# One unit of the softmax sum per block moved from TensorE to VectorE

### Which function is being tuned?

```
s = jnp.concatenate(logits, axis=-1).astype(jnp.float32) * ATTN_SCALE
p = jax.nn.softmax(s, axis=-1).astype(v_all.dtype)
return jnp.einsum('bhqk,bkhv->bqhv', p, v_all)
...
y = jnp.concatenate([a_out, attn * jax.nn.silu(g_b)], axis=-1) @ w_o
return x + gate * y
```

### Which lines change?

`OFF` holds, for each block, how many of its last tiles TensorE sums with a matrix of ones in place of VectorE. It falls by one in blocks 0 to 6 and stays in block 7. For every tile that leaves it, TensorE makes two 128x512 bf16 matmuls fewer and VectorE makes one addition of 128x1024 more.

```diff
-OFF = [2, 3, 3, 2, 2, 2, 2, 2]
+OFF = [1, 2, 2, 1, 1, 1, 1, 2]
```

### Where does the old version spend its time?

The page is one execution under the profiler, slowest core; times in us unless marked ns, Lnnn a source line. Parts: engine busy times, 40 slices in busy tenths (PEclk is TensorE's granted clock), DMA queues, the critical chain, the costliest instruction groups (busy, mean ns, idle before and its releaser), DMA issues.

```text
span 585.7 us, 11883 instructions; the slowest of 8 cores (581.3 to 585.7 us)
## 1 busy us (share of the span) xinstructions
PE 515.5 (88%) x3722; PEld 253.3 (43%) x3754; DVE 404.9 (69%) x548; ACT 380.1 (65%) x613; POOL 72.6 (12%) x71
## 2 busy tenths in 40 slices
PE   0138877998999999999999999999999999999894
PEld 0133334543544544544444444444444444544442
DVE  2222576296556557545787899989879797987956
ACT  3105568776584595565666777768777786867655
POOL 1442510450060060151100000000000000000000
PEclk9999989999999999999999999999999999999999
DMA  8999995052113100007692226220302122140424
GB/s 241 328 328 262 289 272 174 1 119 53 20 24 121 19 1 2 2 0 112 105 242 84 73 52 201 73 73 39 142 4 99 48 73 73 46 163 11 144 73 180
DMA packets 20058, 63.90 MB, mean 109 GB/s; under 512 B 4512, under 2 KB 5408, under 8 KB 17952
## 3 DMA queue, kind: packets, MB, share of 16 engines
q1 hardware_dynamic: 15264, 57.11, 29.4%
q0 software_dynamic: 4736, 6.03, 7.6%
HBM read 58.29 MB, written 10.88 MB: 118 GB/s over the span
## 4 chain that ended last, share of the span: by engine, by line
PE 70%; DMA 10%; DVE 7%; ACT 5%; issue 5%; POOL 1%; SPq 1%; DVEq 0%; ACTq 0%; POOLq 0%
PE p_A L685 14%; PE p_A L484 11%; PE p_M L685 9%; PE p_O L685 9%; DMA s_sgb<-w_in_ga 5%; PE p_O L484 5%; PE p_A L493 4%; DMA s_sgb<-w_ada 4%; DVE s_accD L1548 3%; PE p_O L493 3%; ACT s_PT L1118 2%; PE p_O L786 1%; PE p_A L686 1%; PE p_M L537 1%; PE p_M L786 1%
## 5 line engine op out<-in xcount | busy, mean ns | idle before, releaser
L1118 ACT ACTIVATE s_PT<-p_A 128x1024 bf16<-128x1024 f32 x160 | 163.1, 1024 | 59.6 <-PE p_A L686 48.6
L1548 DVE TENSOR_TENSOR s_accD<-s_accD,s_PT 128x1024 f32<-128x1024 f32 x126 | 154.1, 1223 | 9.8 <-DVE s_accD L1544 0.5
L685 PE MATMUL p_A<-s_QpT,s_ckvT 64*128 64x512 bf16 x320 | 116.3, 376 | 2.9 <-ACT s_PT L1118 1.4
L686 PE MATMUL p_A<-s_QpT,s_ckvT 64*128 64x512 bf16 x320 | 116.7, 378 | 0.0
L685 PEld LDWEIGHTS p_A<-s_QpT,s_ckvT 64*128 64x128 bf16 x320 | 29.7, 93 | 59.2 <-issue 49.0
L685 PE MATMUL p_O<-s_PT,s_ckv_tok 64*128 64x512 bf16 x160 | 47.9, 376 | 0.8 <-DVE s_yres L1517 0.6
L686 PE MATMUL p_A<-s_QrR,s_KrT 64*128 64x512 bf16 x128 | 48.1, 376 | 0.0
L686 PE MATMUL p_O<-s_PT,s_ckv_tok 64*128 64x512 bf16 x160 | 48.0, 376 | 0.0
L685 PE MATMUL p_A<-s_QrR,s_KrT 64*128 64x512 bf16 x128 | 48.0, 375 | 0.0
L685 PE MATMUL p_M<-s_PT,s_ckv_tok 64*128 64x512 bf16 x156 | 46.7, 375 | 0.2
L686 PE MATMUL p_M<-s_PT,s_ckv_tok 64*128 64x512 bf16 x156 | 46.8, 376 | 0.0
(11 more groups left out here) (358 smaller groups left out, 1187.2 us busy)
## 6 DMA issues: line engine op xcount, KB each, us to landing
s_xres<-xs SPq DMA_DIRECT2D x15, 512.0 KB, 3.7
ys<-s_yres SPq DMA_DIRECT2D x12, 512.0 KB, 2.7
s_xin<-xs SPq DMA_DIRECT2D x8, 512.0 KB, 6.3
s_wo_st<-w_o SPq DMA_DIRECT2D x8, 512.0 KB, 4.4
s_xin<-xp SPq DMA_DIRECT2D x4, 512.0 KB, 8.5
s_QpT<-w_ada SPq DMA_DIRECT2D x2, 1024.0 KB, 10.6
s_aout<-w_ada SPq DMA_DIRECT2D x2, 1024.0 KB, 16.3
s_sgb<-w_ada SPq DMA_DIRECT2D x2, 1024.0 KB, 21.7
```

The lines of the kernel that those rows point to most:

```text
L685: pe.matmul(out_lo, lhsT=lhs_lo, rhs=rhs_lo, start=start, stop=stop, skip_group_check=True)
L686: return pe.matmul(out_hi, lhsT=lhs_hi, rhs=rhs_hi, start=start, stop=stop, skip_group_check=True)
L1118: act.activation(out=PT[U % NPT][:, :], in_=psA[U % 2][:, :], func=AF.Exp).then_inc(a_exp, 1)
L1548: dve.tensor_tensor(out=ad[:, :], in0=ad[:, :], in1=PT[U % NPT][:, :], op=ALU.add).then_inc(v_acc, 1)
```

### How fast was the old version?

| | us |
|---|---|
| time, median of 3 runs | 587.63 (586.08 to 589.77) |
| the profiled execution's own time | 587.38 |
| its span, slowest core (all cores) | 585.7 (581.3 to 585.7) |
| PE busy | 515.5 (88%) |
| DVE busy | 404.9 (69%) |
| ACT busy | 380.1 (65%) |

### What was predicted before the run?

TensorE was taken to set the second phase's pace, VectorE close behind and holding it up at block ends. Saving 3.0 us against costs of 3.6 us gave +0.6 us: 588.2 us, range 584.8 to 591.0.

### Did it help?

Change in run time: -0.29%.

The changed kernel took 585.67 us (median of 19 runs, 584.25 to 663.42; the highest is a run in which one die ran at a lower granted clock and is left out of the ratio); the kernel before, run beside it, took 586.95 us (585.59 to 589.77). The ratio is 0.9971, 95% interval 0.9958 to 0.9985: 0.9 to 2.5 us faster. The prediction had 0.6 us slower.

The account below looks back on a forecast made before the run.

Parts of the forecast that it names:

- the sign: Whole kernel: +0.6 us, so slightly slower, 588.2 us; chance 0.03 of faster by over 1%, 0.05 of slower.
- The saving: TensorE, blocks 0 to 6: 14 ones-matmuls removed at 0.21 us each, 3.0 us, all on the path.
- The source of the cost: Block ends: the addition lands before unit 19's row item, whose M_done TensorE needs for the next block's first value product.
- the size of the cost, above all in blocks 3 to 5: Blocks 3, 4, 5: 1.3 us put into 0.69 us idle delays row item and TensorE 0.6 us each, 1.8 us.
- Blocks 1 and 2: Block 1, no idle time before its row item: whole 1.3 us goes to TensorE; block 2, idle 0.78 us: 0.5 us.
- Block 6: End of block 6: VectorE idled 1.52 us there, so the added addition costs nothing.
- The later wait for the sum itself is harmless: Block sums: harmless, since VectorE has already begun the next block's additions when the ones-matmuls start; no cost counted.
- The sum of all: Second phase: costs 1.8 + 0.5 + 1.3 = 3.6 us against 3.0 saved, +0.6 us, no change that matters.

Follow-up runs that it names:

- TensorE's half alone: Kernel before with one unit fewer per block in the ones-matmuls of blocks 0 to 6, and no VectorE addition: 584.07 us, ratio 0.9903.
- VectorE's half alone: Changed kernel, seven additions kept, TensorE summing the block's last unit twice in blocks 0 to 6, so as many ones-matmuls as before: 590.2 us, ratio 1.0017.

### Why the prediction missed the sign

**What happened.** The kernel became 0.3% faster (586.95 to 585.67 us, ratio 0.9971, interval 0.9958 to 0.9985) because TensorE, which sets the pace of the second phase, does two ones-matmuls fewer in each of seven blocks, and that is on the path. With TensorE's half of the change alone the second phase took 297.8 us in place of 300.9, 3.0 us less. The seven additions on VectorE gave 1.7 us of it back (299.5 us with both halves), 1.0 of them in block 1, where VectorE had no idle time. Two other readings of that cost give 2.0 and 2.1 us: the distances inside the blocks of the changed kernel, and VectorE's half alone.

**The saving: right.** The prediction read 0.21 us per matmul from two that stand in a row, 3.0 us for 14. The sum of block 4 became 0.41 us shorter, and the half alone gave 3.0 us (the median of eight cores; 3.4 on two of them).

**The source of the cost: right.** The prediction said that the first value product of a block waits for the last row item on VectorE, and that an addition ahead of that item costs what the idle time there doesn't cover. That the additions cost by standing there is shown: with VectorE's half alone the second phase grew by 2.1 us; with the addition placed after the row item the cost went in blocks 3 to 5 (33.52, 33.07 and 33.12 us between sums, against 33.75, 33.27 and 33.27); and when another item of VectorE's was moved out of block 1, which without the change left 1.12 us of idle time, block 1's addition cost 0.1 us in place of 1.0.

**The step that failed: the size of the cost, above all in blocks 3 to 5.** The prediction said that there the item "ends 0.6 us later, and TensorE with it", three times, 1.8 us. In the changed kernel the sum came 0.23, 0.16 and 0.15 us later behind the last value pair of blocks 3, 4 and 5 (2.51, 2.48 and 2.43 us against 2.28, 2.32 and 2.28), 0.5 us together; with VectorE's half alone the three intervals grew by 0.65. The distance between sums gives 0.2 against the median of TensorE's half alone (33.75, 33.27 and 33.27 us against 33.77, 33.06 and 33.29), and 0.6 against its two cores that lack a pause of 0.15 us before two of the sums. Two errors made this:

- An addition was counted with 1.3 us, its length and the gap behind it. That is the distance between two additions that wait for one another (three of them take 3.88 us, so 1.33 from start to start). Next to other items the addition takes only 1.14 us of VectorE's time: at the end of block 4, after the change, it starts at 449.91 and the row item at 451.05, while it is itself 1.22 long. The item ahead of it, a scaling of 1.28 us, takes 1.20 in the same way (448.71 to 449.91), 0.08 less than its length. So the row item came 0.37 us later (2.34 us behind the start of the scaling, before 1.97), and TensorE's first product 0.39 us. The Trainium skill, on the page "VectorE: DVE Perf Modes", section "The DRAIN you can't avoid", has the next op wait until the pipe of the one before is empty, and adds: "A next op that is not held starts earlier". The trace agrees with the addition, with 1.14 us between the starts of two items that don't wait for one another.
- That delay was taken to reach the end. But TensorE waited once more right behind the first product: for the exponential on ScalarE that still read the tile which TensorE was to fill next. The code has that wait, and the exponential ended 0.15 us before the pair that waited. That cost 0.2 us (score pairs at 454.62 and 455.03, where pairs otherwise follow at 0.21), and the later first product took up that wait: 452.83 to 453.05. Of 0.39 us, 0.2 were left. A delay counts only as far as the next wait doesn't absorb it.

**Blocks 1 and 2: sizes a little high, and another wait than the one named.** 1.3 and 0.5 us were said, 1.0 and 0.4 came (34.47 and 35.02 us between sums against 33.46 and 34.60 with TensorE's half alone). With 1.14 us in place of 1.33 the sum would have been 1.1 (no idle time) and 0.4 (1.14 less 0.78). What the prediction didn't see is that TensorE waits twice for VectorE there: for the row item, and before the sum for the cast of the block's values, which stands behind it. In blocks 1 and 2 the row item is followed by one more addition (L1520) ahead of the cast, and VectorE goes from one to the other without a pause. So with the added addition placed after the row item the first product of block 2 was held only 0.24 us in place of 1.50, but TensorE then stood 1.26 us before the sum, and that interval stayed at 34.47 us. In block 2 this second wait also undoes what the wait for ScalarE absorbs: the sum starts 0.25 us behind the cast after the change (386.99 and 387.24, core 0), so its 0.4 us stay, where blocks 3 to 5, with nearly the same idle time, pay 0.2 each.

**Block 6: right.** 1.52 us of idle time covered the addition: the interval there was 36.65 us with the whole change and 36.67 with TensorE's half alone.

**"The later wait for the sum itself is harmless": right for the additions, incomplete for the sum.** The last addition was long done when the sum began. But the sum of block 1 started 0.25 us behind the end of the cast both before and after the change, whether the first product came early or late, so it was set by VectorE there.

**The sum of all.** Costs of 3.6 us against 3.0 saved gave +0.6; the measured 1.7 against 3.0 gives -1.3. Both are changes of less than 1%, but the sign hung on a difference of two numbers of like size, one of which was about twice too high.

### What carries over to other kernels?

When work goes from the engine that sets the pace to one that is nearly as busy, look in each block for the items of the second engine that the first one waits for, all of them, and subtract the idle time in front of them from the added instruction: here the two with 1.1 us or more paid 0.1 us and nothing, one with 0.8 us paid 0.4, and one with none paid 1.0. Take for the added instruction the distance between starts next to an unrelated item, and look whether the pacing engine has a wait of its own right behind, which takes up what is left: the three blocks with 0.7 us of idle time paid 0.2 us each. A block without room wants another item moved out first; with that the same change gave 2.1 us in the second phase in place of 1.35.

### What did the runs show of the hardware?

VectorE's 128x1024 additions of 1.22 us start 1.33 us apart when each waits for the one before, and 1.14 us apart, so with 0.08 us of overlap, next to an item that doesn't depend on them. Between 287 and 550 us, where every core of both kernels had a granted TensorE clock of 1.00 (2.4 GHz), the same program repeats to within 0.1 us on most cores over blocks of 34 us. So differences of 0.2 us in a block can be read from a trace, if all cores are looked at: some follow a second pattern (33.52 us on two cores where the other six have 33.77). The times of whole runs, with the first phase in them, have intervals 1.6 to 3.7 us wide.
